# Decoder trunk: the first token tile of three layer norms is scaled on ScalarE and gets weight and bias on GpSimd

### What is the reference?

```python
def layer_norm(x, g, b):
    mu = x.mean(-1, keepdims=True)
    var = jnp.square(x - mu).mean(-1, keepdims=True)
    return ((x - mu) * lax.rsqrt(var + LN_EPS)) * g + b

for l in range(2):
    x = layer_norm(ALPHA * x + token_mixer(x, ...), ln1_g[l], ln1_b[l])     # norm 1, norm 3
    f = swiglu(x, ...) if l == 0 else moe_swiglu(x, ...)                    # dense FFN, then 8 experts
    x = layer_norm(ALPHA * x + f, ln2_g[l], ln2_b[l])                       # norm 2, norm 4
```

### What does the change do?

In norms 1 to 3, tile 0 no longer gets its two normalising steps on VectorE. VectorE computes the reciprocal deviation and the product minus mean times reciprocal deviation, and goes on to tile 1. ScalarE writes `X * rstd - mean * rstd` in place, in two halves, and GpSimd multiplies each half by the weight and adds the bias, in two instructions a half with a semaphore between them. `norm_rdy` then counts only tile 1 (and norm 4), `norm0_rdy` the halves of tile 0. Tile 1 and norm 4 are left as they were, and so is TensorE's order.

```diff
 # TensorE, to_features
-                            pe.wait_ge(norm_rdy, 2 * TT * (n - 1) + 2 * t + k // 4 + 1)
+                            pe.wait_ge(norm_rdy if t else norm0_rdy, 2 * (n - 1) + k // 4 + 1)
 # ScalarE, norm(n), for each tile t
                     act.wait_ge(var_rdy, TT * (n - 1) + t + 1)
                     activate(rstd[:, t:t + 1], mv[:, t, 1:2], ACT.Sqrt, bias=eps[:, :]).then_inc(std_rdy, 1)
+                    if t == 0 and n < 4:
+                        act.wait_ge(rstd_rdy, n)
+                        for c in range(2):
+                            at = slice(c * 512, (c + 1) * 512)
+                            activate(X[:, 0, at], X[:, 0, at], ACT.Identity, bias=rstd[:, 2:3],
+                                     scale=rstd[:, 0:1]).then_inc(unit_rdy, 1)
                     if n < 3 or (n == 3 and t == 0):
                         split(NEXT[n] - 2 + t + RING)
                     if n == 3:
                         high(n, 2 * t)
                         high(n, 2 * t + 1)
 # GpSimd, new, ahead of the routing
+            def norm_first_tokens(n):
+                pool.wait_ge(lnp_in, 16 * n)
+                for c in range(2):
+                    at = slice(c * 512, (c + 1) * 512)
+                    pool.wait_ge(unit_rdy, 2 * (n - 1) + c + 1)
+                    link(g.tensor_tensor(X[:, 0, at], X[:, 0, at], lnp[:, 0, at], ALU.mult))
+                    g.tensor_tensor(X[:, 0, at], X[:, 0, at], lnp[:, 1, at], ALU.add).then_inc(norm0_rdy, 1)
+
+            for n in (1, 2, 3):
+                norm_first_tokens(n)
 # VectorE, norm_tokens(n, t)
                 dve.wait_ge(std_rdy, TT * (n - 1) + t + 1)
-                chain.link(v.reciprocal(rstd[:, t:t + 1], rstd[:, t:t + 1]))
+                last = v.reciprocal(rstd[:, t:t + 1], rstd[:, t:t + 1])
+                if t == 0 and n < 4:
+                    chain.link(last)
+                    v.scalar_tensor_tensor(rstd[:, 2:3], mv[:, 0, 0:1], -1.0, rstd[:, 0:1], ALU.mult,
+                                           ALU.mult).then_inc(rstd_rdy, 1)
+                    return
+                chain.link(last)
                 dve.wait_ge(lnp_in, 16 * n)
```

More of the change, by code:

```diff
@@ L254, in trunk @@
         z_hi_rdy, vt_ps, v_rdy = sem("z_hi_rdy"), sem("vt_ps"), sem("v_rdy")
+        rstd_rdy, unit_rdy, norm0_rdy = sem("rstd_rdy"), sem("unit_rdy"), sem("norm0_rdy")
         hid_rdy, ht_ps, hbias_rdy, hidT_rdy, w2_ps, kc_rdy = (
@@ L1189, in _ @@
             norm(1)
-            act.wait_ge(norm_rdy, 2 * TT)
+            act.wait_ge(norm_rdy, 2)
             load_norm(2)
@@ L1195, in _ @@
             norm(3)
-            act.wait_ge(norm_rdy, 2 * TT * 3)
+            act.wait_ge(norm_rdy, 6)
+            act.wait_ge(norm0_rdy, 6)
             act.dma_start(x_rows.rearrange("(t p) d -> p t d", p=P), X[:, :, :]).then_inc(rows_out, 16)
@@ L1206, in _ @@
             for t in range(TT):
-                act.wait_ge(norm_rdy, 2 * TT * 3 + 2 * t + 2)
+                act.wait_ge(norm_rdy, 6 + 2 * t + 2)
                 act.dma_start(out[t * P:(t + 1) * P, :], X[:, t, :]).then_inc(out_dma, 16)
```

### What did one profiled run look like?

How to read it: one execution, slowest core, us unless ns; L and a number is a source line. 1 busy time by engine, 2 the same in 40 slices (tenths; PEclk the granted TensorE clock), 3 DMA queues, 4 the chain that set the end, 5 groups by cost and what they waited for, 6 DMA issues and landing times.

```text
span 1846.1 us, 29565 instructions
## 1 busy us (share of the span) xinstructions
PE 1820.9 (99%) x10905; PEld 1587.3 (86%) x10905; DVE 1457.5 (79%) x1670; ACT 1179.3 (64%) x1441; POOL 56.1 (3%) x37
## 2 busy tenths in 40 slices
PE   9999999999999999999999999999999999999996
PEld 8999998999979999997888888888888888888884
DVE  6675677544566675668999989999999999999998
ACT  6544444443447444446778787787787877877874
POOL 0000000000000000002101001000010010100100
PEclk9999999999999999999999999999999999999998
DMA  9544445555537333455999999999999999999994
GB/s 379 190 162 147 169 165 184 183 196 188 182 137 270 141 138 138 160 206 192 378 375 353 379 362 376 378 337 390 370 354 381 357 376 375 334 395 369 357 381 171
DMA packets 72478, 511.07 MB, mean 277 GB/s; under 512 B 8160, under 2 KB 8544, under 8 KB 11616
## 3 DMA queue, kind: packets, MB, share of 16 engines
q1 hardware_dynamic: 69552, 498.09, 71.4%
q0 software_dynamic: 1584, 5.77, 1.0%
q10 hardware_dynamic: 1280, 6.32, 0.9%
HBM read 508.06 MB, written 2.10 MB: 276 GB/s over the span
## 4 chain that ended last, share of the span: by engine, by line
PE 87%; DVE 6%; ACT 3%; issue 2%; DMA 1%; SPq 0%; DVEq 0%; ACTq 0%
PE PS L398 16%; PE PS L400 16%; PE PS L399 16%; PE PS L371 10%; PE PS L372 10%; PE PS L373 10%; DVE w_lo L1273 2%; DVE w_lo L1270 1%; PE PS L825 1%; DVE merged L1762 1%; ACT w_hi L913 1%; PE PS L557 1%; PE PS L589 1%; PE PS L384 1%; DMA raw<-wstream 1%
## 5 line engine op out<-in xcount | busy, mean ns | idle before, releaser
L1270 DVE TENSOR_TENSOR w_lo<-raw,w_hi 128x1024 fp32r<-128x1024 f32 x471 | 575.3, 1221 | 223.1 <-ACT w_hi L913 221.8
L913 ACT ACTIVATE w_hi<-raw 128x1024 fp32r<-128x1024 f32 x471 | 499.1, 1060 | 274.7 <-PE PS L400 203.6
L1273 DVE TENSOR_TENSOR w_lo<-raw,w_hi 128x1024 fp32r<-128x1024 f32 x471 | 573.4, 1217 | 0.0
L914 ACT ACTIVATE w_hi<-raw 128x1024 fp32r<-128x1024 f32 x471 | 493.5, 1048 | 0.0
L398 PE MATMUL PS<-w_hi,xT_hi 128*128 128x512 f32 x960 | 380.0, 396 | 0.6 <-DVE w_lo L1273 0.2
L371 PE MATMUL PS<-xT_hi,w_hi 128*128 128x256 f32 x1312 | 376.3, 287 | 0.2 <-DVE w_lo L1273 0.2
L400 PE MATMUL PS<-w_hi,xT_lo 128*128 128x512 f32 x960 | 374.5, 390 | 0.0
L399 PE MATMUL PS<-w_lo,xT_hi 128*128 128x512 f32 x960 | 373.8, 389 | 0.0
L372 PE MATMUL PS<-xT_lo,w_hi 128*128 128x256 f32 x1312 | 371.1, 283 | 0.0
L373 PE MATMUL PS<-xT_hi,w_lo 128*128 128x256 f32 x1312 | 371.0, 283 | 0.0
L371 PEld LDWEIGHTS PS<-xT_hi,w_hi 128*128 128x128 f32 x1312 | 251.3, 192 | 9.1 <-issue 6.8
(11 more groups left out here) (261 smaller groups left out, 1567.5 us busy)
## 6 DMA issues: line engine op xcount, KB each, us to landing
raw<-wstream SPq DMA_DIRECT2D x471, 1024.0 KB, 6.8
soft<-ln ACTq DMA_DIRECT2D x4, 1024.0 KB, 5.6
X<-x SPq DMA_DIRECT2D x2, 512.0 KB, 4.1
raw<-wstream SPq DMA_DIRECT2D x4, 256.0 KB, 7.2
x_rows<-X ACTq DMA_DIRECT2D x1, 1024.0 KB, 4.9
out<-X ACTq DMA_DIRECT2D x2, 512.0 KB, 3.7
cst<-consts SPq DMA_DIRECT2D x1, 906.0 KB, 14.5
sm<-small SPq DMA_DIRECT2D x1, 364.5 KB, 15.7
```

The source lines that it names most:

```text
L913: activate(w_hi[:, at % RING, 0:SUB // 2], src[:, 0:SUB // 2], ACT.Copy).then_inc(half_done, 1)
L914: activate(w_hi[:, at % RING, SUB // 2:SUB], src[:, SUB // 2:SUB], ACT.Copy).then_inc(hi_done, 1)
L1270: v.tensor_tensor(w_lo[:, at % RING, 0:SUB // 2], src[:, 0:SUB // 2], w_hi[:, at % RING, 0:SUB // 2], ALU.subtract)
L1273: v.tensor_tensor(w_lo[:, at % RING, SUB // 2:SUB], src[:, SUB // 2:SUB], w_hi[:, at % RING, SUB // 2:SUB], ALU.subtract).then_inc(lo_done, 1)
```

### How long did it take before?

| what | value |
| --- | --- |
| time, median of 3 runs (lowest to highest) | 1847.23 us (1846.99 to 1847.29) |
| the profiled execution | 1848.0 us, span in the trace 1846.1 us |
| TensorE matmuls busy | 1820.9 us (99%) |
| VectorE busy | 1457.5 us (79%) |
| ScalarE busy | 1179.3 us (64%) |
| GpSimd busy | 56.1 us (3%), 37 instructions |
| chain that ended last | PE 87%, DVE 6%, ACT 3%, issue 2%, DMA 1% |

### What happened to the run time?

New time over old: 1.0068, so slower.

The changed kernel took 1859.57 us (median, 1857.48 to 1860.45) against 1847.22 us: 12.35 us slower, ratio 1.0068 with a 95% interval of 1.0056 to 1.0081. The profiled execution took 1860.45 us, its span in the trace is 1858.6 us.

What follows compares the result with a forecast made beforehand. The prediction took the kernel as bound by TensorE, which waits in the norms for normalised tiles. Losses of +2.0 (norm 1), +1.2 to +2.2 (norm 2) and +2.2 us (norm 3) summed to about +6: 1853.3 us, range 1850.3 to 1857.5.

Steps and rivals of the forecast that it cites:

- The direction and the path: Norms 1 to 3: a later tile 0 delays tile 1's transposes through TensorE's fixed order; slower, chance 0.84.
- VectorE's time on tile 0 is free in norms 1 and 3: Norm 1: VectorE finishes tile 0 at 298.25, before the stage's last matmul ends, so freeing it buys nothing; norm 3 likewise.
- only norm 2 can gain: Norm 2: tile 1 queues 2.8 us behind tile 0's steps, TensorE idle 1.54 us; the gain is hidden behind the fillers.
- The step that failed: TensorE after tile 0's wait: in norm 1 the fillers take 3.62 us, then tile 1 is transposed at 305.1, +2.0 us.
- Norm 3, forecast at +2.2 us: Norm 3: 840.09 becomes about 842.3, +2.2 us, as ScalarE takes tile 1's square root after copying tile 0's transposes.
- norm 2, forecast at +1.2 to +2.2: Norm 2: GpSimd ends near 546.5 or a microsecond later; after transposes and fillers, 550.8 to 551.7 instead of 549.53.
- GpSimd was mis-sized: Tile 0 in norms 1 to 3: four GpSimd instructions of 512 columns, estimated at 1.05 us each.
- the 6 us that were forecast at full clock: Norms 1 to 3 together: a loss of about 6 us, giving 1853.3 us.
- The reason given for norm 3: Norm 3: ScalarE takes tile 1's square root only after copying tile 0's transposes, +2.2 us.
- The collision of GpSimd and VectorE: Norm 2: GpSimd ends a microsecond later than 546.5 if it collides with VectorE's steps on tile 1.

### Why the kernel became slower, and why by twice the forecast

The main cause is the duration of GpSimd's four instructions in each of the first three layer norms: about 1.3 us each, 5.24 us in a row, on a tile that TensorE needs first. With the same instructions on 8 columns instead of 512 (weight and bias then left out for the rest) the kernel took 1845.11 us, against 1847.14 us before and 1859.57 us with the change.

**The direction and the path were right.** The prediction said that VectorE's time on tile 0 is free in norms 1 and 3, since VectorE waits there for the stage's last matmul anyway, that only norm 2 can gain, and that TensorE's order (transposes of tile 0, filler matmuls whose result nobody reads, transposes of tile 1) passes a later tile 0 on to tile 1. With GpSimd's work cut to 8 columns norm 2 gained 2.07 us, norm 1 nothing, and in norm 3 tile 1's transposes began when they had before. With TensorE kept busy in the new waits the kernel took 1854.79 us, and with most fillers between the two tiles taken out as well 1850.59 us: 4.2 us had been carried through the fillers, as far as the clock in norm 3 had no part in them.

**The step that failed: everything on TensorE after the wait was priced at full clock.** The forecast took the fillers as 3.62 us, as they were before, and the transposes and, in norm 3, the router's first matmuls likewise. But the change makes TensorE idle ahead of them (1.29 us busy in 5.40 us of norm 2, 0.79 in 3.00 us of norm 3), and the granted clock then fell: to a mean of 0.57 over the next 3 us in norm 2 and to 0.50 in norm 3, the 1.2 GHz level. Eight router matmuls took 1.84 us instead of 1.03, the eight fillers that the trace shows 3.62 us where nine had taken 2.12. Norm 3, forecast at +2.2 us, lost 6.4 us; norm 2, forecast at +1.2 to +2.2, lost 3.3. With filler matmuls in the waits norm 2 kept its clock and lost 1.9 us, within the forecast, and the kernel got 4.8 of its 12.35 us back. The Trainium skill (TensorE: Matmul & The Clock Gate, What's actually happening) says that half rate is the default state and that activity lifts it; the trace agrees, with 0.50 over nine microseconds (847 to 856 us) behind a stretch of waiting and 0.94 over the three after them, behind 5.7 us of work in 6. The rows do not settle when the clock falls: in the kernel before it fell to a mean of 0.54 (847 to 850 us) in the routing of tokens to experts, behind router matmuls of 16 columns, where the profile shows TensorE busy 2.96 of the 3 us ahead.

**GpSimd was mis-sized too, by less.** The forecast took 1.05 us an instruction, scaled from a small instruction of the routing, 4.2 us for the four; measured were 1.28 us each, and 5.24 us from the first start to the last end. That is 1.0 us a norm, and three times that on the forecast of 1853.3 us is an estimate of 1856.4 us; the rest of the way to 1859.57 us needs the clock. The Trainium skill (GPSIMD Engine Reference, Performance versus the Vector engine) has 4497 ns for 2048 columns; a quarter is an estimate of 1.12 us, and the trace is 14% above it. The 7.65 us that were lost with the waits filled (interval 4.8 to 10 us) stand against the 6 us that were forecast at full clock; in the one trace of that kernel norm 3 had still lost its clock.

**The reason given for norm 3 did not set its end, but stood right behind.** The prediction said that ScalarE takes tile 1's square root behind the copies of tile 0, 2.2 us later than before. It does, at 848.51 us, 3.2 us late once the earlier stages' 5.26 us are taken off. But VectorE began its last step on tile 1 at 850.48 us and TensorE came to transpose the tile only at 854.28 us, with no wait: TensorE's own slow sequence ended last. With the waits filled and fewer fillers between the tiles, norm 3 kept its clock, tile 1's transposes waited for VectorE again, and they began 2.7 us late: then it was the square root that set the end, and most of the 3.4 us that this kernel still lost lie there.

**The collision of GpSimd and VectorE was there, and cost little.** The forecast allowed up to a microsecond for it in norm 2. GpSimd's last instruction there, which TensorE waits for, took 1.59 us against 1.26 to 1.30 for the other eleven: 0.3 us. VectorE's first step on tile 1, in two halves, took 3.00 us instead of 1.41. TensorE was behind its fillers until later than that, so only with the fillers taken out does tile 1 wait for VectorE again.

How the clock shares out between the norms in a given run stays open: with norm 3 put back as before the kernel took 1854.54 us, and the clock fell in norm 1, where it had held with the full change.

### What carries over to other kernels?

Moving work to an idle engine pays only if that engine delivers before the consumer wants the result: here VectorE was ahead of the last matmul by itself, and a slower helper made the first tile late. When a change makes TensorE wait somewhere new, price what follows the wait at both clock levels, and widen the range for it. Filler matmuls placed behind a wait do not keep the clock up in the wait, and they pass its delay on.

### What did the runs show of the hardware that was not expected?

- A GpSimd elementwise instruction on 128x512 float32 took 1.28 us, against 0.75 us for a VectorE instruction with two SBUF inputs of that size, and 0.20 us on 128x8.
- VectorE instructions with two inputs in SBUF got longer while GpSimd ran: two took 2.18 us in norm 1 and 3.00 us in norm 2 instead of 1.41. The addition that reads one input from PSUM did not: 0.69 us at 298.09 us, while GpSimd worked, as before. The Trainium skill (SBUF — State Buffer, SBUF: two separate sides) says that a VectorE instruction with two SBUF inputs and a GpSimd instruction that reads SBUF exclude each other, each for its whole length; the trace agrees in kind, with 3.00 us for 1.41. Norm 2, before and from the changed kernel:

```profile
547.28 1.41 DVE L1325 SCALAR_TENSOR_TENSOR X<-X,mv,soft 128x512 f32<-128x512 f32 x2
```

```profile
547.16 3.00 DVE L1351 SCALAR_TENSOR_TENSOR X<-X,mv,soft 128x512 f32<-128x512 f32 x2
...
548.02 1.59 POOL L1232 TENSOR_TENSOR X<-X,soft 128x512 f32<-128x512 f32 x1
```

- The same code with the same waits kept the clock in norm 1 of one execution (fifteen fillers in 3.40 us) and lost it in another (sixteen in 5.30 us).
